# The last two weight tiles in alternating halves, and the last attention pair between the output product's chunks

## Chip, cores and metric

One Trainium2 chip, one program on its 8 cores. Each core computes 64 of the 512 tokens of the output. The metric is device time in microseconds (us) of the slowest core.

## What is computed

One decoder layer on x (512 tokens, 2048 wide). RWKV-7 time mixing and forgetting attention share an input and an output projection; an MLP, a gated per-layer input and a final norm follow.

```python
u = rmsnorm(x, norm_mix)
z = u @ w_in                          # r, k, v, three small groups | fq, fk, fv, ff
y_rw  = rwkv7_mixer(shifted(z[..., :N_SHIFT]), ...)     # 16 heads of 64
y_fox = fox_mixer(fq, fk, fv, ff + b_f, q_norm, k_norm) # 16 heads of 64, causal, with decay
h = x + concatenate([y_rw, y_fox]) @ w_out
h = h + square(relu(rmsnorm(h, norm_mlp) @ w_ff1)) @ w_ff2
h = h + sigmoid(rmsnorm(h, norm_ple) @ w_ple_gate) * (p @ w_ple_proj)
out = rmsnorm(h, norm_final)
```

## The kernel before

Everything is in float32; the input product splits x and the weights in a high and a low part. Each engine runs a list of its own, in order, and waits on semaphores.

**Input product.** The columns of w_in that are needed for all tokens come in NT = 34 tiles of 128 (TILES); the last four are fk and fv of the attention pairs 6 and 7, so tile 32 is fk 7 and tile 33 is fv 7. A tile is taken in two halves of UK = 8 slices of x_all; a half is a unit, 68 in all. For a unit SP loads w_raw (three buffers), ScalarE writes w_hi (L934), GpSimd w_lo (L1487), and TensorE makes three matmuls for each slice (L814 to L816) into acc, of which there are two banks. VectorE's evict (L1383) multiplies a finished tile by rstd and frees its bank.

**Hooks.** After each slice TensorE calls side(n), n counting the slices from 0 to 543; the lists of ScalarE and VectorE run over the same n, and n goes on to ALL_HOOKS. The steps of the two mixers are laid on these hooks. An attention pair has 29 steps from hook FOX[i]: square of fk (0), sums of squares (3, L745), root and reciprocal (4 to 8), kh (9), logits (13, L749, L750), maximum and exponential (14 to 17), transposes of fv (18), scaled probabilities (19), their transposes (23), heads (27, L768) and their copy to fox_out (28). FOX[7] is 528, so pair 7 runs from the last tile's first slice to hook 556. The time mixing's closing steps stand at hooks 507 to 522: VectorE's last ones wait for y_weighed, which GpSimd signals in L1483 and L1485, between units 66 and 67 of its own list, once unit_done is 66.

**Chunks.** The products after the mixers take their weights in 162 chunks of 1 MB: 16 of w_out, 2 of w_ple, 64 of w_ff1, 64 of w_ff2, 16 of w_gate. RING = 19 slots lie in memory that earlier stages free: 2 spare ones, 3 of the features, 3 of the algebra (after the last scan), 8 in x_all (q = 8 to 15, two slices each), 3 in the tile weights' buffers. SP issues them in order. A slot in x_all is free when the last tile has read its two slices:

```python
for q in X_SLOTS:
    sp.wait_ge(sg("x_spent"), past("x_spent") + q - X_SLOTS[0] + 1)
    chunk(q)
sp.wait_ge(sg("unit_done"), 2 * NT)
for q in W_SLOTS:
    chunk(q)
sp.wait_ge(sg("side_done"), 2)
```

Behind side_done (ScalarE and VectorE at the end of their hooks, pair 7's heads included) come x_own, pT and the chunks from q = 19, each when the chunk that held its slot is done. TensorE multiplies a chunk in L905. The chunks of w_out stand in the order k = 8 to 14 (attention pairs 0 to 6), 0 to 7 (time mixing), 15 (pair 7). TensorE starts them when all of fox_taken, 16, is there.

Of the kernel before, what the change touches and what calls it, by code (L numbers as in the profile page):

```python
# [26 lines left out]
KT = D // P  # L27
HD = 64
DR = 1024
NPAIR = DR // P  # L30
# [21 lines left out]
TILES = ["xwa", "ff"] + [None] * (4 * NPAIR)  # L52
# [5 lines left out]
NT = len(TILES)  # L58
UK = KT // 2
HOOKS = KT  # L60

LEVELS = 3
U_STEP = LEVELS + 12
SCANS = 9
FEATURE_STEPS, FOX_STEPS = 27, 29
# [17 lines left out]

FOX = []
for _i in range(NPAIR):
    _at = max([HOOKS * (TILES.index(("fk", _i)) + 1), HOOKS * TILES.index(("fv", _i))] + [_r + FOX_STEPS for _r in FOX[-1:]])
    while meets(_at):
        _at += 1  # L90
    FOX.append(_at)
# [28 lines left out]
GATE_TAKEN, BONUS, BONUS_TAKEN, Y_DONE = (Y_BEGIN + _n for _n in (7, 9, 10, 15))  # L120
ALL_HOOKS = max(HOOKS * NT, Y_DONE + 1, FOX[-1] + FOX_STEPS)
HC = NC // 2


def algebra_at(i, n):
# [80 lines left out]
def build(nc, xT, x_own, pT, par_in, wa_in, w_tiles, w_first, g2, w_out, w_ff1, w_ff2, w_gate, w_ple, norm_final, consts, amask_in, valid_in, out):  # L206
# [3 lines left out]
    def sg(name):  # L210
        name = AGAIN.get(name, (name, 0))[0]
        if name not in sems:
            sems[name] = ctx.enter_context(nc.semaphore(name))
        return sems[name]
# [156 lines left out]
    u = relu  # L371
# [12 lines left out]
    acc = bank[6:8]  # L384
# [70 lines left out]
    with nc.Block() as block:  # L455

        @block.sync
        def _(sp):
            sp.dma_start(par[:, :], par_in).then_inc(sg("par_landed"), 16)
            sp.dma_start(x_near[:, :, :], xT[:, :, T - OWN - 1:T]).then_inc(sg("near_landed"), 16)  # L460

            for k in range(KT):
                if k >= F_RAW:
                    sp.wait_ge(sg("first_done"), k - F_RAW + 1)
                sp.dma_start(f_raw[k % F_RAW][:, :], w_first[k]).then_inc(sg(f"first_landed{k % F_RAW}"), 16)
                if k in WINDOW_AT:
                    m = WINDOW_AT.index(k)
                    sp.dma_start(x_raw[:, 2 * m:2 * m + 2, :], xT[:, 2 * m:2 * m + 2, :]).then_inc(sg(f"x_landed{m}"), 16)
                if k == KT - 5:
                    sp.dma_start(cst[:, :], consts).then_inc(sg("const_landed"), 16)  # L470

            def chunk(q):

                if q >= RING:
                    sp.wait_ge(sg("c_done"), q - RING + 1)
                sp.dma_start(c_raw[q % RING][:, :], chunks[q][3]).then_inc(sg(landed(q)[0]), 16)


            for n in range(2 * NT):
                if n - 2 > 0:  # L480
                    sp.wait_ge(sg("w_split"), n - 2)
                sp.dma_start(w_raw[:, n % 3, :, :], w_tiles[n // 2, :, n % 2 * UK:(n % 2 + 1) * UK, :]).then_inc(sg(f"w_landed{n % 3}"), 16)
                if n == 2:
                    for dst, src in ((amask[:, :], amask_in), (lora_w[:, :], wa_in)):
                        sp.dma_start(dst, src).then_inc(sg("side_landed"), 16)
                    sp.wait_ge(sg("token_sums_done"), 1)
                    sp.dma_start(valid[:, :], valid_in).then_inc(sg("valid_landed"), 16)
                if n in (NT, NT + 4):
                    chunk((n - NT) // 4)
                if n == 2 * NT - 7:  # L490
                    sp.wait_ge(sg("features_ready"), NPAIR)
                    sp.wait_ge(sg("v_turned"), 2 * NPAIR)
                    for q in FEATURE_SLOTS:
                        chunk(q)
                if n == 2 * NT - 6:

                    sp.wait_ge(sg("q_done"), 10 * NPAIR - 6)
                    for dst, src in ((g2a[:, :], g2[0, 0:P, :]), (g2b[:, :], g2[0, P:GATE, :])):
                        sp.dma_start(dst, src).then_inc(sg("g2_landed"), 16)

            sp.wait_ge(sg("y_taken"), NPAIR)
            for q in ALG_SLOTS:
# [8 lines that stand above are left out]
            for g in range(2):  # L511
                sp.dma_start(h[heads[g], :], x_own[:, g * HALF:(g + 1) * HALF]).then_inc(sg("own_landed"), 16)
            sp.dma_start(p_raw[:, :, :], pT).then_inc(sg("own_landed"), 16)
            for q in range(RING, NQ):
                chunk(q)
                if q == RING + last_of[("ple", 0)]:
                    for g in range(2):
                        sp.dma_start(nf[heads[g], :], norm_final[:, g * HALF:(g + 1) * HALF].broadcast_to([OWN, HALF])).then_inc(
                            sg("final_gain_landed"), 16)
            for j in range(2):  # L520
                sp.wait_ge(sg("out_ready"), past("out_ready") + j + 1)
                for g in range(2):
                    f = slice(g * HALF + j * BANK, g * HALF + (j + 1) * BANK)
                    sp.dma_start(out[:, f], u[heads[g], j * BANK:(j + 1) * BANK]).then_inc(sg("out_stored"), 16)
            sp.wait_ge(sg("out_stored"), past("out_stored") + 64)

        @block.tensor
        def _(pe):
# [271 lines left out]
                    fox(i, n - FOX[i])  # L800

            pe.wait_ge(sg("x_lo"), KT)
            for g in range(NT):
                for a in range(2):
                    pe.wait_ge(sg("w_split"), 2 * g + a + 1)
                    if a == 0:
                        if g - 1 > 0:
                            pe.wait_ge(sg("acc_taken"), g - 1)
                    if g == 1:
                        pe.wait_ge(sg("mean_square_ready"), 1)  # L810
                    for k in range(UK):
                        kt = a * UK + k
                        wh, wl = w_hi[:, a, k, :], w_lo[:, a, k, :]
                        mm(acc[g % 2][:, :], wh, x_all[:, kt, 0, :], start=kt == 0, stop=False)  # L814
                        mm(acc[g % 2][:, :], wh, x_all[:, kt, 1, :], start=False, stop=False)  # L815
                        last = mm(acc[g % 2][:, :], wl, x_all[:, kt, 0, :], start=False, stop=kt == KT - 1)  # L816
                        if k == UK - 1:
                            last.then_inc(sg("unit_done"), 1)
                        if g == NT - 1 and kt % 2:
                            if k == UK - 1:  # L820
                                pe.wait_ge(sg("unit_done"), 2 * g + a + 1)
                                pe.sem_inc(sg("x_spent"), 1)
                            else:
                                last.then_inc(sg("x_spent"), 1)
                        side(g * HOOKS + kt)
            for n in range(HOOKS * NT, ALL_HOOKS):
                side(n)


            pe.wait_ge(sg("fox_taken"), 2 * NPAIR)  # L830


            def turn_rows(m):

# [20 lines left out]
            def turn_hidden(g):  # L855

                for j in range(2):
                    pe.wait_ge(sg("relu_done"), past("relu_done") + 2 * g + j + 1)
                    pe.wait_ge(sg("operand_gained"), past("operand_gained") + 2)
                    if g:  # L860
                        pe.wait_ge(sg("hidden_squared"), past("hidden_squared") + 2 * g - 1 + j)
                    for b in range(4):
                        at = j * BANK + b * P
                        last = nc.tensor.transpose(bank[4 + j][:, b * P:(b + 1) * P], relu[:, at:at + P], ident)
                    last.then_inc(sg("hidden_turned"), 1)
# [7 lines left out]
                j, at = part_of(k)  # L873
                return hid[:, k // KT, j, at, :] if what == "ff2" else act_op[:, j, at, :]

            for q, (what, g, k, _) in enumerate(chunks):
                pair = PAIR_OF[(what, g)]
                if what == "out" and q in starts:
                    pe.wait_ge(sg("y_taken"), NPAIR)
                if what == "out" and k == 0:  # L880
                    pe.wait_ge(sg("y_finished"), past("y_finished") + 1)
                if what == "ple" and q in starts:
# [30 lines left out]
                    sum_squares(what == "gate")  # L913
                if what in ("ff1", "ff2") and (what, g) != ("ff1", 0) and k == (blocks[2] if what == "ff1" else 2):
                    turn_hidden(g - 1 if what == "ff1" else FF // D - 1)
            sum_squares(2)

        @block.scalar
# [199 lines left out]
        def _(dve):  # L1118
# [241 lines left out]

            def evict(g):

                dve.wait_ge(sg("unit_done"), 2 * g + 2)
                tile = TILES[g]
                r = slice(0, P)
                if tile == "xwa":
# [20 lines left out]
            for n in range(ALL_HOOKS):  # L1387
# [19 lines left out]
                for i in range(NPAIR):  # L1407
# [3 lines left out]
                    for m in algebra_at(i, n):  # L1411
                        algebra(i, m)
                    fox(i, n - FOX[i])
                if n % HOOKS == HOOKS - 1 and n // HOOKS < NT:
                    evict(n // HOOKS)

            dve.wait_ge(sg("y_taken"), NPAIR)
            dve.wait_ge(sg("heads_done"), NPAIR)
# [136 lines left out]
```

## Time and profile before

| | us |
|---|---|
| median of 3 runs | 1235.76 |
| fastest and slowest of them | 1233.89, 1298.66 |
| profiled execution | 1227.16 |
| its span on the slowest core (core 7) | 1225.4 |
| TensorE busy in it | 1010.9 (82%) |

The profile is of one execution, so its times of events belong to the 1227.16 us. All rows are of core 7. Times of events count from the span's start. PE is TensorE, PEld its weight loads, DVE VectorE, ACT ScalarE, POOL GpSimd, SP the queue that issues the loads.

### The profile page before, as it was taken

To read this page: it belongs to the slowest core of one execution; us is meant where nothing else is said; L and a number is where in the kernel's file an instruction comes from. 1 tells how busy PE (TensorE), PEld (TensorE's weight loads), DVE (VectorE), ACT (ScalarE), POOL (GpSimd) and SP (SyncE) were. 2 spreads that over 40 slices of the span, in tenths; PEclk is the share of its full clock that TensorE was granted. 3 is DMA by queue.
4 is the path that set the end of the run, shared out by engine and by line. 5 is a ranking of instruction groups with operands and counts; after the bars stand their busy time and mean duration, and the time that the engine had idled before them with its cause. 6 is when DMAs were issued, how large, how long until landed. Compare 5 with 4: busy or idle time off the path is not lost.

```text
span 1225.4 us, 23150 instructions; the slowest of 8 cores (1216.0 to 1225.4 us)
## 1 busy us (share of the span) xinstructions
PE 1010.9 (82%) x10356; PEld 595.2 (49%) x10356; DVE 426.1 (35%) x822; ACT 268.7 (22%) x446; POOL 170.6 (14%) x80
## 2 busy tenths in 40 slices
PE   4789899999999999999999988966666666666664
PEld 1238677776777776777777664321111111211121
DVE  2508647456575748366565331100000000000011
ACT  2414433343324242342422131000000000000001
POOL 0013322222222222222123120000000000000000
PEclk9899999999999999999999988999999999999998
DMA  8983211111121311111142429999999999999994
GB/s 258 336 277 104 86 50 58 53 54 60 47 105 37 105 54 53 53 63 48 49 137 78 145 78 309 338 329 350 342 346 340 336 344 338 343 347 334 346 345 176
DMA packets 41345, 234.42 MB, mean 191 GB/s; under 512 B 6384, under 2 KB 6640, under 8 KB 18336
## 3 DMA queue, kind: packets, MB, share of 16 engines
q1 hardware_dynamic: 41248, 232.95, 56.3%
q8 instruction: 82, 1.34, 0.4%
q14 instruction: 15, 0.12, 0.1%
HBM read 232.41 MB, written 0.52 MB: 190 GB/s over the span
## 4 chain that ended last, share of the span: by engine, by line
PE 48%; DMA 38%; DVE 7%; ACT 3%; issue 2%; SPq 1%; POOL 0%; DVEq 0%; ACTq 0%
DMA c_raw<-w_ff 27%; PE bank L550 11%; PE bank L814 10%; PE bank L816 8%; PE bank L815 8%; DMA c_raw<-w_gate 5%; PE bank L905 5%; DMA f_raw<-w_first 4%; DMA w_raw<-w_tiles 2%; DVE x L1261 1%; PE bank L768 1%; PE bank L750 1%; PE bank L595 1%; DVE rf L1344 1%; DVE rn L1233 1%
## 5 line engine op out<-in xcount | busy, mean ns | idle before, releaser
L1487 POOL TENSOR_TENSOR w_lo<-w_raw,w_hi 128x1024 fp32r<-128x1024 f32 x68 | 164.9, 2426 | 549.1 <-ACT w_hi L934 549.1
L814 PE MATMUL bank<-x_all,w_hi 128*128 128x512 f32 x544 | 240.0, 441 | 0.9 <-POOL w_lo L1487 0.8
L816 PE MATMUL bank<-x_all,w_lo 128*128 128x512 f32 x544 | 214.9, 395 | 0.0
L815 PE MATMUL bank<-x_all,w_hi 128*128 128x512 f32 x544 | 214.7, 395 | 0.0
L905 PE MATMUL bank<-c_raw,act_op 128*64 128x512 f32 x640 | 153.0, 602 | 73.3 <-DMA c_raw<-w_ff 59.3
L905 PE MATMUL bank<-c_raw,hid 128*64 128x512 f32 x512 | 126.9, 616 | 70.2 <-DMA c_raw<-w_ff 69.2
L1425 DVE TENSOR_TENSOR h<-bank,h 128x512 f32<-128x512 f32 x4 | 2.8, 692 | 405.0 <-PE bank L905 404.8
L905 PEld LDWEIGHTS bank<-c_raw,act_op 128*64 128x64 f32 x640 | 42.7, 136 | 179.2 <-DMA c_raw<-w_ff 89.0
L814 PEld LDWEIGHTS bank<-x_all,w_hi 128*128 128x128 f32 x544 | 103.0, 189 | 42.0 <-issue 16.6
L905 PEld LDWEIGHTS bank<-c_raw,hid 128*64 128x64 f32 x512 | 37.6, 138 | 158.8 <-issue 157.0
L816 PEld LDWEIGHTS bank<-x_all,w_lo 128*128 128x128 f32 x544 | 103.1, 189 | 23.4
L815 PEld LDWEIGHTS bank<-x_all,w_hi 128*128 128x128 f32 x544 | 103.6, 190 | 20.4 <-issue 4.6
L934 ACT ACTIVATE w_hi<-w_raw 128x1024 fp32r<-128x1024 f32 x68 | 71.9, 1058 | 142.5 <-PE bank L816 114.6
L539 PE MATMUL bank<-f_raw,x_near 128*64 128x512 f32 (+1 forms) x192 | 42.9, 591 | 30.9 <-DMA f_raw<-w_first 30.8
L1088 ACT ACTIVATE relu<-h 128x512 f32<-128x512 f32 x6 | 3.8, 630 | 218.2 <-DVE h L1425 216.6
L539 PEld LDWEIGHTS bank<-f_raw,x_near 128*64 128x64 f32 x192 | 14.7, 155 | 67.2 <-issue 38.8
L550 PE MATMUL bank<-pm,nt 64*64 64x64 f32 x1280 | 46.3, 221 | 0.0
L550 PE MATMUL bank<-qm,ptm 64*64 64x64 f32 x1248 | 45.8, 221 | 0.0
L550 PEld LDWEIGHTS bank<-pm,nt 64*64 64x64 f32 x1280 | 41.1, 134 | 7.3 <-issue 7.2
L1297 DVE TENSOR_TENSOR qm<-bank,cst 128x256 f32<-128x256 f32 x80 | 33.4, 423 | 32.4 <-PE bank L550 31.2
L550 PEld LDWEIGHTS bank<-qm,ptm 64*64 64x64 f32 x1248 | 40.7, 134 | 7.5 <-issue 7.3
L1306 DVE TENSOR_TENSOR pm<-pm,bank 128x256 f32<-128x256 f32 x64 | 26.7, 418 | 48.3 <-PE bank L550 48.2
(253 smaller groups left out, 1142.4 us busy)
## 6 DMA issues: line engine op xcount, KB each, us to landing
c_raw<-w_ff SPq DMA_DIRECT2D x128, 1024.0 KB, 33.3
w_raw<-w_tiles SPq DMA_DIRECT2D x68, 512.0 KB, 3.6
f_raw<-w_first SPq DMA_DIRECT2D x16, 1104.0 KB, 24.1
c_raw<-w_out SPq DMA_DIRECT2D x16, 1024.0 KB, 9.3
c_raw<-w_gate SPq DMA_DIRECT2D x16, 1024.0 KB, 33.3
x_raw<-xT SPq DMA_DIRECT2D x8, 512.0 KB, 21.2
c_raw<-w_ple SPq DMA_DIRECT2D x2, 1024.0 KB, 18.0
cst<-consts SPq DMA_DIRECT2D x1, 1384.0 KB, 28.9
```

The lines of the kernel that those rows point to most:

```text
L539: mm(bank[n][ph, 0:width], a, f[:, c0:c0 + width], start=k == 0, stop=k == KT - 1, skip_group_check=True)
L550: return mm(b[o, at:at + C], lhs(i), rhs(i), start=True, stop=True, skip_group_check=True)
L595: mm(s[4][:, :], lora_w[0:64, i * P:(i + 1) * P], tx[0:64, :], start=True, stop=True).then_inc(sg("decay_done"), 1)
L750: mm(s[4][:, :], const(C_CSEL + i * P, P, slice(0, 2 * NPAIR)), c16[:, :], start=False, stop=True).then_inc(sg("logits_done"), 1)
L814: mm(acc[g % 2][:, :], wh, x_all[:, kt, 0, :], start=kt == 0, stop=False)
L815: mm(acc[g % 2][:, :], wh, x_all[:, kt, 1, :], start=False, stop=False)
L816: last = mm(acc[g % 2][:, :], wl, x_all[:, kt, 0, :], start=False, stop=kt == KT - 1)
L905: last = mm(bank[pair + j][ph, :], a, c_raw[q % RING][:, f], start=q in starts, stop=q in ends, skip_group_check=True)
L934: A(w_hi[:, u % 2, :, :], w_raw[:, u % 3, :, :], ACT.Copy).then_inc(sg("w_hi_ready"), 1)
L1297: V.tensor_tensor(qm[:, cs, :], f_left, by_chunk(C_LVT + lv * C, HC), ALU.mult).then_inc(sg("q_taken"), 1)
L1306: V.tensor_tensor(pm[:, cs, :], pm[:, cs, :], f_right, ALU.add).then_inc(sg("p_added"), 1)
L1487: G.tensor_tensor(w_lo[:, n % 2, :, :], w_raw[:, n % 3, :, :], w_hi[:, n % 2, :, :].bitcast(F32), ALU.subtract).then_inc(sg("w_split"), 1)
```

## The change

The order of the units becomes a list: the last two tiles are taken as first half of tile 32, first half of tile 33, second half of 32, second half of 33. The loads, the waits and the evictions follow that list. FOX[7] becomes 536, so pair 7's steps start with the last unit. The body of the loop over the chunks becomes a function weights(q); its first seven calls (w_out k = 8 to 14) stand after the hooks FOX[7] + 9, 11, 14, 16, 19, 21 and 24 of TensorE's list, and ask for the heads of pairs 0 to 6 only; the wait for pair 7's moves to chunk k = 15.

```diff
+UNITS = [(g, a) for g in range(NT - 2) for a in range(2)] + [(g, a) for a in range(2) for g in (NT - 2, NT - 1)]
+TILE_DONE = {g: UNITS.index((g, 1)) + 1 for g in range(NT)}
...
-    _at = max([HOOKS * (TILES.index(("fk", _i)) + 1), HOOKS * TILES.index(("fv", _i))] + [_r + FOX_STEPS for _r in FOX[-1:]])
+    _at = max([UK * TILE_DONE[TILES.index(("fk", _i))], HOOKS * TILES.index(("fv", _i))] + [_r + FOX_STEPS for _r in FOX[-1:]])
...
+OUT_AT = [FOX[-1] + _n for _n in (9, 11, 14, 16, 19, 21, 24)]
...
-                sp.dma_start(w_raw[:, n % 3, :, :], w_tiles[n // 2, :, n % 2 * UK:(n % 2 + 1) * UK, :]).then_inc(sg(f"w_landed{n % 3}"), 16)
+                tile, a = UNITS[n]
+                sp.dma_start(w_raw[:, n % 3, :, :], w_tiles[tile, :, a * UK:(a + 1) * UK, :]).then_inc(sg(f"w_landed{n % 3}"), 16)
...
-            for g in range(NT):
-                for a in range(2):
-                    pe.wait_ge(sg("w_split"), 2 * g + a + 1)
+            for u, (g, a) in enumerate(UNITS):
+                pe.wait_ge(sg("w_split"), u + 1)
...
-                        side(g * HOOKS + kt)
-            for n in range(HOOKS * NT, ALL_HOOKS):
-                side(n)
-            pe.wait_ge(sg("fox_taken"), 2 * NPAIR)
+                    side(u * UK + k)
...
-            for q, (what, g, k, _) in enumerate(chunks):
+            def weights(q):
+                what, g, k, _ = chunks[q]
                 pair = PAIR_OF[(what, g)]
                 if what == "out" and q in starts:
                     pe.wait_ge(sg("y_taken"), NPAIR)
+                    pe.wait_ge(sg("fox_taken"), 2 * NPAIR - 2)
+                if what == "out" and k == KT - 1:
+                    pe.wait_ge(sg("fox_taken"), 2 * NPAIR)
...
+            for n in range(HOOKS * NT, ALL_HOOKS):
+                side(n)
+                if n in OUT_AT:
+                    weights(OUT_AT.index(n))
+            for q in range(len(OUT_AT), NQ):
+                weights(q)
...
-                dve.wait_ge(sg("unit_done"), 2 * g + 2)
+                dve.wait_ge(sg("unit_done"), TILE_DONE[g])
...
-                if n % HOOKS == HOOKS - 1 and n // HOOKS < NT:
-                    evict(n // HOOKS)
+                if (n + 1) % UK == 0 and (n + 1) // UK in TILE_DONE.values():
+                    evict(UNITS[n // UK][0])
```

## Rows read from the trace of the kernel before

**Rows 1.** The page's forty slices: what the loads move.

```profile
GB/s 258 336 277 104 86 50 58 53 54 60 47 105 37 105 54 53 53 63 48 49 137 78 145 78 309 338 329 350 342 346 340 336 344 338 343 347 334 346 345 176
```

**Rows 2.** Chain of waits from 620 us: start, length, what.

```profile
800.36 30.91 DMA c_raw<-w_ff
...
1180.41 31.03 DMA c_raw<-w_gate
```

**Rows 3.** Windows of 4 us: five engines' busy time, PEclk, DMA share, GB/s.

```profile
700.00:704.00 4.00, 4.00 (x14) 3.25 (x14) 0.00 (x0) 0.00 (x0) 0.00 (x0) 0.50 0.98 313
...
708.00:712.00 4.00, 4.00 (x14) 2.48 (x13) 1.28 (x2) 1.65 (x3) 0.00 (x0) 0.76 0.02 4
...
748.00:752.00 4.00, 3.45 (x12) 2.10 (x14) 0.00 (x0) 0.43 (x2) 0.00 (x0) 0.50 0.99 311
```

**Rows 4.** Timeline of SP from 692 to 765 us: start, length, issues.

```profile
726.02 8.73 SPq L476 DMA_DIRECT2D c_raw<-w_out  x3
...
735.91 8.33 SPq L476 DMA_DIRECT2D c_raw<-w_out  x5
744.28 1.10 SPq L476 DMA_DIRECT2D c_raw<-w_ple  x2
745.43 0.56 SPq L476 DMA_DIRECT2D c_raw<-w_ff  x1
749.95 1.14 SPq L512 DMA_DIRECT2D h<-x_own  x2
```

**Rows 5.** Windows of 1 us, columns as in rows 3.

```profile
728.00:729.00 1.00, 0.00 (x0) 0.00 (x0) 0.97 (x3) 0.00 (x0) 0.00 (x0) 1.00 0.70 98
...
734.00:735.00 1.00, 1.00 (x6) 0.82 (x5) 1.00 (x2) 0.89 (x1) 0.00 (x0) 1.00 0.09 33
```

**Rows 6.** Issues of 735.8 to 737 and of 745.3 to 746: us to landing.

```profile
c_raw<-w_out SPq DMA_DIRECT2D x1, 1024.0 KB, 8.5
...
c_raw<-w_ple SPq DMA_DIRECT2D x1, 1024.0 KB, 19.3
```

**Rows 7.** Waits of SP's queue, 743 to 755 us: total, times, longest.

```profile
SPq L512 <- ACTq L1076: 4.0, 1, 4.0
```

**Rows 8.** Timeline of TensorE, 716 to 735 us; idle time before in brackets.

```profile
717.97 0.48 PE L814 MATMUL bank<-x_all,w_hi 128*128 128x512 f32 x1
...
719.44 0.40 PE L814 MATMUL bank<-x_all,w_hi 128*128 128x512 f32 x1
...
720.82 1.05 PE L768 MATMUL bank<-prt,vft 128*128 128x128 f32 x8
...
724.47 0.39 PE L814 MATMUL bank<-x_all,w_hi 128*128 128x512 f32 x1
...
730.25 1.94 PE L745 MATMUL bank<-kh,cst 128*128 128x512 f32 x2 [2.90 <-ACT kh L1033]
```

**Rows 9.** The same timeline to 765 us: time mixing's end and pair 7.

```profile
725.72 1.04 POOL L1485 TENSOR_TENSOR yb<-yb,par 128x512 f32<-128x512 f32 x1
...
728.85 0.68 DVE L1383 TENSOR_TENSOR zfk<-bank,rstd 128x512 f32<-128x512 f32 x1
...
730.11 1.04 ACT L934 ACTIVATE w_hi<-w_raw 128x1024 fp32r<-128x1024 f32 x1
...
731.23 2.37 POOL L1487 TENSOR_TENSOR w_lo<-w_raw,w_hi 128x1024 fp32r<-128x1024 f32 x1 [4.47 <-ACT w_hi L934]
...
732.23 0.69 DVE L1340 TENSOR_SCALAR rf<-bank 128x512 f32<-128x512 f32 x1 [2.69 <-PE bank L745]
...
737.03 0.75 DVE L1347 SCALAR_TENSOR_TENSOR kh<-zfk,par,rf 128x512 f32<-128x512 f32 x1
...
740.14 1.02 PE L749 MATMUL bank<-kh,qbd 128*128 128x512 f32 x2
...
744.99 0.72 ACT L1042 ACTIVATE pr<-pr,rinv 128x512 f32<-128x512 f32 x1 [0.23 <-DVE rinv L1359]
```

**Rows 10.** Groups by form, 754 to 800 us: count, busy us, mean ns.

```profile
L905 PE MATMUL bank<-c_raw,yc 128*64 128x512 f32 x64 | 13.9, 592 | 0.0
```

More of the change, by code:

```diff
@@ L802, in _ @@
             pe.wait_ge(sg("x_lo"), KT)
-            for g in range(NT):
-                for a in range(2):
-                    pe.wait_ge(sg("w_split"), 2 * g + a + 1)
[L806 to L816, printed above, removed]
-                        if k == UK - 1:
[L818 to L824, printed above, removed]
-                        side(g * HOOKS + kt)
@@ L826, in _ @@
-            for n in range(HOOKS * NT, ALL_HOOKS):
-                side(n)
-            pe.wait_ge(sg("fox_taken"), 2 * NPAIR)
+            for u, (g, a) in enumerate(UNITS):
+                pe.wait_ge(sg("w_split"), u + 1)
+                if a == 0:
+                    if g - 1 > 0:
+                        pe.wait_ge(sg("acc_taken"), g - 1)
+                if (g, a) == (1, 0):
+                    pe.wait_ge(sg("mean_square_ready"), 1)
+                for k in range(UK):
+                    kt = a * UK + k
+                    wh, wl = w_hi[:, u % 2, k, :], w_lo[:, u % 2, k, :]
+                    mm(acc[g % 2][:, :], wh, x_all[:, kt, 0, :], start=kt == 0, stop=False)
+                    mm(acc[g % 2][:, :], wh, x_all[:, kt, 1, :], start=False, stop=False)
+                    last = mm(acc[g % 2][:, :], wl, x_all[:, kt, 0, :], start=False, stop=kt == KT - 1)
+                    if k == UK - 1:
+                        last.then_inc(sg("unit_done"), 1)
+                    if g == NT - 1 and kt % 2:
+                        if k == UK - 1:
+                            pe.wait_ge(sg("unit_done"), u + 1)
+                            pe.sem_inc(sg("x_spent"), 1)
+                        else:
+                            last.then_inc(sg("x_spent"), 1)
+                    side(u * UK + k)
```

## The prediction

> **What bounds the kernel now.** I read the forty slices of the page first. From about 735 us to the end the core moves some 340 GB/s, and just before that come two thin slices, 145 and 78 GB/s [rows 1]. Then the chain of waits: from 800 us on it is almost nothing but the landing of weight chunks, down to the gate's at 1180 to 1211 us [rows 2]. So the last 450 us are one stream of 1 MB loads that SP issues in order, and TensorE waits for it. The end lies where the stream ends, plus some 14 us of closing steps that the change leaves alone. The question is therefore not how long TensorE works around 740 us, but when the stream starts and whether it ever runs dry.
>
> The windows answer the first half: five windows of 4 us from 708 to 728 move next to nothing, the first of which is shown [rows 3]. SP's timeline tells why [rows 4]. Chunks q = 8 to 15 go into slots that are pairs of slices of x_all, which come free only while the last tile is multiplied: three issues from 726.02 to about 734.4, five from 735.91 to about 743.9, then the three slots of the tile weights, the last (q = 18) at 745.43. Traffic starts some 2.1 us after an issue (726.02; the window of 728 shows a share of 0.70 [rows 5]). The first two chunks are through at about 734.0, as the next window is empty again [rows 5]: 2.9 us each. The stream is continuous from about 734.4 + 2.1 = 736.5. From there a chunk takes 3.28 us: q = 11 lands at 735.91 + 8.5 = 744.4, q = 17, the second of the two w_ple, at 744.8 + 19.3 = 764.1 [rows 4, 6], six chunks in 19.7 us. So the nine chunks q = 10 to 18 are through at 736.5 + 9 x 3.28 = **766.0**. Behind them stand x_own, pT and all chunks from q = 19, which SP holds until both side_done arrive (L510), at 749.95 [rows 4]; what it waits for there is the end of ScalarE's steps [rows 7]. That gate opens 16 us before the backlog is through, so it costs nothing now.
>
> **The change, part by part.** It adds no arithmetic, no byte and no transfer; every term is a time of release.
>
> (a) *Slots 8 to 11.* Tile 33's first half becomes unit 65, hooks 520 to 527, instead of 528 to 535; tile 32's first half has used the same x slices in unit 64. Hooks 520 and 521 take 717.97 to 719.44 [rows 8], and most others a little less: 0.7 us a hook. The old first issue, at 726.02, comes about 0.2 us after hook 529, which starts 0.7 us after 724.47, has ended. So the new ones come after hooks 521, 523, 525 and 527 at 719.6, 721.0, 723.3 and 724.9. The first byte moves at 721.7, and four chunks at 2.9 us end at 733.4. What unit 65 needs is there: at its place, 717.97, TensorE waits for no weights [rows 8], and the bank it takes was freed by tile 31's eviction long before.
>
> (b) *Units 66 and 67.* Now TensorE stands 2.90 us in front of L745 [rows 8], because tile 32's eviction (728.85) is queued on VectorE behind the time mixing's last steps, which wait for GpSimd's L1485 (725.72); ScalarE's w_hi for the last unit (730.11) is queued behind pair 7's square, and GpSimd's w_lo behind w_hi (731.23, 2.37 us) [rows 9]. After the change pair 7's steps start at hook 536, not 528, so no square stands ahead of w_hi: it runs at unit_done 66, about 724.7, and w_lo follows L1485 at 726.8 and ends at 729.2. Unit 66 runs from 724.9 (the wait for its own matmul, 0.4 us, moves into hook 527) for 8 x 0.7 to 730.5, so the weights are there with 1.3 us to spare. Tile 32's eviction and the square, 0.7 us each with their hand-over, end near 732.1, before hook 539's sums at 733.3. With 1 us for these, unit 67 ends at 737.1. The issues of q = 12 to 15 fall at 732.1, 733.5, 735.9 and 737.3, q = 18 by 739. The stream goes on at 732.1 + 2.1 = 734.2, after 0.8 us of nothing, and seven chunks at 3.28 us end at **757.2**.
>
> (c) *Out chunks between pair 7's steps.* Nothing is added; 7 of the 16 chunks move from behind the heads into the pauses. Their operands (pairs 0 to 6) and loads (q = 0 to 7 are issued before 726 us) are long there. The eight chunks of the time mixing's rows, which run at full clock, take 13.9 us [rows 10], 1.74 each; I take 1.7. TensorE earns some 12 us by this, which the stream hides: TensorE waits for loads from 800 us on already [rows 2], and will only do so earlier.
>
> (d) *The gate.* What the moved chunks delay is pair 7, since TensorE takes them in order, and behind pair 7's heads waits SP with x_own and every chunk from q = 19. The sums end at 734.3. From the start of rf to the end of kh the steps take 732.23 to 737.78, 5.55 us [rows 9], and tile 33's eviction (0.69) now falls inside: kh at 740.6. Two chunks fill 737.3 to 740.7. Logits to scaled probabilities take 740.14 to 745.71, 5.57 us [rows 9], and are hidden behind TensorE's own list: logits 2.1, two chunks 3.4, transposes of fv 0.6, two chunks 3.4, transposes of the probabilities 0.65, one chunk 1.7, heads 1.05 at full clock [rows 8], so 740.8 + 12.9 = 753.7. The gate opens at about 753.9, **4 us later** than now, and its loads move at 756.0. The backlog lasts to 757.2, so the gate stays covered, by 1.2 us.
>
> Sum: what follows the gate starts at 757.2 in place of 766.0, **8.8 us earlier**, and the end with it. The profiled execution's 1227.16 us would become 1218; it lies 8.6 us under the median of the shown runs, and a shift of the stream moves both alike, so 1235.76 - 8.8 = **1227 us**. Bounds of the unknown, the new chunks' rate: at the 2.9 us of the first two throughout, the backlog ends at 734.2 + 7 x 2.9 = 754.5 and the gate's 756.0 decides: 10 us. At 3.28 us for all eleven, 757.8: 8 us. I take the mixed value, since each stretch is nearest to its own row.
>
> The trace moves a chunk in 2.9 us while the stream is short and in 3.28 us later [rows 4 to 6]. The Trainium skill (HBM Reference, Access) says that two cores share a memory domain, that a lone stream is measured well above its share, and that with both streaming each gets about 358 GB/s; by that figure an estimate is 2.93 us a chunk, a backlog that ends at 754.7, and 10 us of gain, set by the gate. The trace agrees in kind; its long stretch, some 340 GB/s [rows 1], is under that figure.
>
> **Rivals.** *The gate eats it.* Where pair 7 is late by x us more than worked out, the stream runs dry for x - 1.2; with 6 to 10 us little or nothing is left, 1232 to 1236. For it: TensorE alternates between chunks and steps seven times, with 1.2 us of cover. Against: every duration in (d) but the chunk's comes from a row.
>
> *The clock, and slower.* TensorE's granted clock is at its lower level, 0.50, from 748 to 752 us, after the pauses of pair 7, and also from 700 to 704, where it was busy without a pause [rows 3]. If it falls while chunks and steps alternate, seven chunks cost 1.7 us more each and logits, transposes and heads some 3.5 us: the gate opens 15.4 us later, at 769.3, its loads move at 771.4, and the end lies 5.4 us behind the old: 1241. It decides from a gate at 763.9, 10 us later than worked out. For it: both stretches. Against: the pauses ahead of the clock's fall at 748 are those that the chunks now fill, and the same chunks soon run at full clock in the trace.
>
> *Half of it.* If the low weights of unit 67 come some 6 us late, as they do now, slots 12 to 15 come no earlier and only (a) remains: four chunks are through at 733.4, the other seven run from 737.3 + 2.1 to 762.4: 3.6 us, 1232. *No effect*, since something other than the stream sets the end: against it stands the chain [rows 2]; 1236.
>
> *More.* If all the idle time from 708 to 728 [rows 3] were filled, 20 us: 1216. Nothing frees a slot of x_all before 719 us, so little speaks for it.
>
> **Numbers.** Forecast (1224 to 1230) 0.64; gate 0.14; half 0.09; no effect 0.05; clock 0.04; more 0.04. The range takes in the forecast, half, most of the gate and no effect, and below it the 8.6 us by which executions of one kernel differ here: 1217 to 1237. About 2% (25 us) is what a measurement of this kernel can tell from no change. Faster by over that needs more than the whole idle time: 0.03. Slower by over that needs a gate some 35 us late: 0.02. Within: 0.95.
>
> **What would show it.** Right: four issues between 719 and 725 us, four between 731 and 738; no window from 722 to 757 without traffic, save some tenths; no idle time in front of L745; x_own issued at 754; the first wait of the tail for a landing some 15 us before 800; the same rate in the tail. Wrong: an idle window of the loads around the gate, a clock of 0.50 between 737 and 754, or TensorE waiting at unit 67 for w_lo.

## The result, and the profile after

The median of five runs is 1227.52 us (1224.47 to 1283.66) against 1235.76 us before; the ratio is **0.9934, interval 0.9912 to 0.9956**: 8.2 us less, with 1227 forecast. That is within 2%, and the interval stays clear of 1. In some executions the cores of one die show a lower granted clock; executions that are clearly longer by this are left out of every ratio here, and where few others remain, spans are compared as well: for each pair of cores (0 and 1, and so on) whose granted clock was 0.965 or more on both, the longer of the two spans, and the median over all such pairs of all runs ("pair span").

The two profiled executions do not show this by their totals: 1227.16 before, 1227.52 after, since the one of before lay 8.6 us under its median, and the slowest core is another one, core 0 instead of 7. So events are compared from a common mark, the first of the heads of attention pair 6 (L768, now L774), which neither part of the change can move: 720.82 before, 723.71 after. From this mark to the span's end the two cores take 504.6 and 501.7 us, 2.9 less, and the median of the eight cores 502.5 and 498.6, 3.9 less. So this pair of executions shows where the change acts, but not all of what the timed runs gained; the account of the sum below comes back to this. All rows that follow are of core 0 of the changed kernel; line numbers have moved (L476 is L481, L512 is L518, L745 is L751).

What the loads move in the page's forty slices:

```profile
GB/s 256 334 281 105 87 44 62 53 54 53 53 99 43 105 54 54 53 53 54 53 124 91 94 172 319 344 332 339 345 338 335 340 339 339 339 340 340 340 336 156
```

The chain of waits of the tail (start, length, what):

```profile
794.38 31.85 DMA c_raw<-w_ff
...
1179.68 31.74 DMA c_raw<-w_gate
```

The tail keeps its rate of some 340 GB/s [rows 1]. Counted from the mark, the first of the waits shown starts 8.9 us earlier than before [rows 2], but the last landing comes only 2.9 us earlier. The last thin slice ahead of the stream has grown from 78 to 172 GB/s, the one before it has gone from 145 to 94. SP's timeline (start, length, issues), which answers [rows 4]:

```profile
722.52 0.33 SPq L481 DMA_DIRECT2D c_raw<-w_out  x1
...
734.75 5.40 SPq L481 DMA_DIRECT2D c_raw<-w_out  x4
740.19 1.37 SPq L481 DMA_DIRECT2D c_raw<-w_ple  x2
741.61 0.74 SPq L481 DMA_DIRECT2D c_raw<-w_ff  x1
757.15 1.17 SPq L518 DMA_DIRECT2D h<-x_own  x2
```

Windows of 4 us, columns as in [rows 3]:

```profile
720.00:724.00 4.00, 4.00 (x22) 3.31 (x21) 1.06 (x2) 1.54 (x2) 1.18 (x1) 1.00 0.00 0
724.00:728.00 4.00, 3.85 (x21) 2.99 (x21) 0.00 (x0) 0.82 (x3) 1.61 (x2) 1.00 0.87 264
...
748.00:752.00 4.00, 4.00 (x22) 1.36 (x20) 0.16 (x1) 1.63 (x4) 0.00 (x0) 1.00 0.98 340
...
756.00:760.00 4.00, 4.00 (x22) 1.93 (x24) 0.00 (x0) 0.44 (x2) 0.00 (x0) 1.00 0.97 331
760.00:764.00 4.00, 4.00 (x22) 1.38 (x20) 0.00 (x0) 0.00 (x0) 0.00 (x0) 1.00 0.84 210
```

The loads run from 724.5 on, and the gap that stood at 734 before [rows 5] is gone: from 728 to 738 the thinnest window of 1 us, that at 732, moves 279 GB/s. The 0.8 us of nothing that were forecast, 736.3 to 737.1 when counted from the mark, did not come: the windows there move 287 and 303 GB/s. TensorE's clock stays at its upper level, 0.99 or 1.00, in every window from 712 to 800 us, where 0.50 stood at 748 [rows 3]. The window of 760 to 764 us is thin, as x_own passes there. It passes slowly in the kernel before as well, but with the DMA engines full, a share of 1.03 where 0.84 stands now:

```profile
764.00:768.00 4.00, 4.00 (x22) 1.38 (x20) 0.00 (x0) 0.00 (x0) 0.00 (x0) 1.00 1.03 277
```

The timeline of the steps, which answers [rows 8, 9]:

```profile
723.71 0.49 PE L774 MATMUL bank<-prt,vft 128*128 128x128 f32 x3
...
727.61 1.06 ACT L944 ACTIVATE w_hi<-w_raw 128x1024 fp32r<-128x1024 f32 x1 [2.35 <-PE bank L821]
...
729.60 2.39 POOL L1497 TENSOR_TENSOR w_lo<-w_raw,w_hi 128x1024 fp32r<-128x1024 f32 x1
...
733.19 0.39 PE L819 MATMUL bank<-x_all,w_hi 128*128 128x512 f32 x1
...
735.91 1.02 PE L751 MATMUL bank<-kh,cst 128*128 128x512 f32 x2
...
742.60 0.75 DVE L1357 SCALAR_TENSOR_TENSOR kh<-zfk,par,rf 128x512 f32<-128x512 f32 x1
...
745.69 3.65 PE L909 MATMUL bank<-c_raw,fox_out 128*64 128x512 f32 x16
```

L751 has no bracket: the 2.90 us of idle time are gone. w_lo ends at 731.99, and the last unit starts at 733.19 without waiting for it, 1.2 us later; 1.3 were forecast. From the mark, in us:

| | before | forecast | after |
|---|---|---|---|
| first issue into x_all | +5.2 | -1.2 | -1.2 |
| fifth issue into x_all (q = 12) | +16.8 | +11.3 | +11.0 |
| q = 18 | +24.6 | +18.2 | +17.9 |
| gate (issue of x_own) | +29.1 | +33.1 | +33.4 |

### The profile page after: what moved, and what is told of

Its sections match the earlier page's. It is cut to its first block, busy times and chain, and to the rows that moved or that the text cites. A ratio compares the mean times of both kernels' runs of the same rounds, so it can differ in the third digit from the quotient of the medians.

```text
span 1225.4 us, 23150 instructions; the slowest of 8 cores (1214.4 to 1225.4 us)
## 1 busy us (share of the span) xinstructions
PE 1011.3 (83%) x10356; PEld 595.7 (49%) x10356; DVE 428.9 (35%) x822; ACT 269.0 (22%) x446; POOL 170.6 (14%) x80
## 4 chain that ended last, share of the span: by engine, by line
PE 49%; DMA 38%; DVE 7%; ACT 2%; issue 2%; SPq 1%; POOL 0%; DVEq 0%; ACTq 0%
DMA c_raw<-w_ff 27%; PE bank L556 11%; PE bank L819 10%; PE bank L821 8%; PE bank L820 8%; PE bank L909 5%; DMA c_raw<-w_gate 5%; DMA f_raw<-w_first 4%; DMA w_raw<-w_tiles 2%; DVE x L1271 1%; PE bank L601 1%; PE bank L756 1%; PE bank L755 1%; PE bank L774 1%; DVE rf L1354 1%
## 6 DMA issues: line engine op xcount, KB each, us to landing
c_raw<-w_gate SPq DMA_DIRECT2D x16, 1024.0 KB, 33.1
```

## The experiments

Eleven runs, in three groups, each group on one chip with runs of the kernel before beside it.

**First group: what carries the gain, and what the gate costs.**

e0, the kernel before, unchanged. Expected: 

> The kernel before, unchanged, for a ratio of nothing to itself and a profile taken on the same chip and in the same hour as the experiments. Both theories: ratio 1.000, within 0.003. In its profile the first chunk goes into x_all some 5.2 us after the heads of pair 6 (726.02 against 720.82 in the shown profile), side_done releases x_own 24 us after that issue, and the time from that first issue to the span's end says what the tail costs: 496 to 499 us on the eight cores of the shown profile, about 500 in that of the changed kernel, although the stream theory wants 2.4 us less there than before. Stream theory: the same tail as in the changed kernel's profile here, 502 to 503. Rival (the early chunks slow the tail down): 497 here too.

Ratio 1.0019 (0.9992 to 1.0045); pair span 1225.6, that of the runs beside it 1226.5. From the first issue to the span's end its cores with clocks of 0.976 and 0.978 take 498.4 and 498.5 us: neither the 502 to 503 of the one side nor the 497 of the other. This figure differs by over 3 us between the cores of one profile (496 to 499 in the shown one of before, 495.8 to 499.2 in that of e4 below, 498.7 to 502.9 in the shown one of the changed kernel), so single profiles can't settle 3 us of tail; the question is left to the timed runs.

e1, the alternating halves alone:

```diff
-OUT_AT = [FOX[-1] + _n for _n in (9, 11, 14, 16, 19, 21, 24)]
+OUT_AT = []
```

Expected: 

> The alternating halves and pair 7 at hook 536, but all output chunks behind pair 7's heads. Stream theory (the gain is the earlier release of the slots, the moved chunks earn nothing): slots 8 to 15 come free as in the changed kernel, the gate opens earlier, near 750, the stream stays covered, 1227 us, ratio 0.993. Rival (TensorE's 7 chunks earlier are worth something): 0.996 to 1.000.

One run alone counts (1222.05 us), so there is no interval; the pair span is 1219.5, 7.0 under the kernel before. Its gate opens at 33.2 us after the first issue, only 1.4 us earlier than in the changed kernel and 2.8 later than expected. TensorE pauses between pair 7's steps, as no chunks fill the pauses here; its granted clock falls to 0.50, and the steps take longer. The logits of L755 take 2.08 us, against 1.13 in the changed kernel. A window of 4 us of e1's core 4, then a row of its timeline and one of core 0 of the changed kernel:

```profile
744.00:748.00 4.00, 1.86 (x5) 0.72 (x4) 1.75 (x4) 1.22 (x3) 0.00 (x0) 0.50 0.97 336
```

```profile
740.74 2.08 PE L755 MATMUL bank<-kh,qbd 128*128 128x512 f32 x2 [3.71 <-DVE kh L1357]
...
743.58 1.13 PE L755 MATMUL bank<-kh,qbd 128*128 128x512 f32 x2
```

So the moved chunks fill the pauses and keep the clock up, and they delay the gate by 1.4 us, not by the 12.8 that seven of them take.

e2, the moved chunks alone (old order of units, pair 7 at hook 528):

```diff
-UNITS = [(g, a) for g in range(NT - 2) for a in range(2)] + [(g, a) for a in range(2) for g in (NT - 2, NT - 1)]
+UNITS = [(g, a) for g in range(NT) for a in range(2)]
...
-OUT_AT = [FOX[-1] + _n for _n in (9, 11, 14, 16, 19, 21, 24)]
+OUT_AT = [FOX[-1] + _n for _n in (16, 17, 19, 20, 21, 24, 25)]
```

Expected: 

> The old order of the halves and pair 7 at hook 528, but the first seven output chunks between its steps from hook 544 on. Stream theory: the slots come free as before, the gate opens some 8 us later (near 758) but before the backlog ends at 766, so nothing changes: ratio 1.000. Rival (the chunks carry the gain): 0.993 to 0.996.

Ratio 1.0010 (0.9978 to 1.0043), pair span 1227.25 against 1226.5. The gate opens 9.0 us later than before (32.9 after the first issue, 23.9 before) and still costs nothing: it is covered, as forecast.

e3, twice as many chunks ahead of pair 7's heads:

```diff
-OUT_AT = [FOX[-1] + _n for _n in (9, 11, 14, 16, 19, 21, 24)]
+OUT_AT = [FOX[-1] + _n for _n in (8, 9, 10, 11, 14, 15, 16, 17, 19, 20, 21, 22, 24, 25)]
```

Expected: 

> The changed kernel with 14 output chunks ahead of pair 7's heads in place of 7. Stream theory with the gate's price: seven chunks at 1.74 us put the gate 12 us later, at 766 by the times of the prediction; the backlog ends at 757, so the loads lie idle for some 10 us and the end comes 10 to 11 us later than in the changed kernel: ratio 1.001 to 1.003, with an idle stretch of the loads just ahead of x_own. Rival (the gate costs nothing, as the loads catch up later or TensorE sets the end): 0.993.

Ratio 1.0056 (1.0033 to 1.0080), more than the 1.001 to 1.003 expected; pair span 1230.8, 4.3 above the kernel before and 11.3 above e1. (The changed kernel was not run on this chip; e8 and e9 below put it within 0.7 us of e1's kernel.) SP's timeline and windows of 4 us of core 4 show the dry stretch:

```profile
721.19 17.63 SPq L481 DMA_DIRECT2D c_raw<-w_out  x8
...
740.11 0.63 SPq L481 DMA_DIRECT2D c_raw<-w_ff  x1
767.83 1.16 SPq L518 DMA_DIRECT2D h<-x_own  x2
```

```profile
752.00:756.00 4.00, 4.00 (x22) 1.46 (x20) 0.00 (x0) 0.50 (x1) 0.00 (x0) 1.00 1.00 401
756.00:760.00 4.00, 4.00 (x22) 1.30 (x20) 0.00 (x0) 0.10 (x1) 0.00 (x0) 1.00 0.26 109
760.00:764.00 4.00, 4.00 (x22) 1.42 (x20) 0.00 (x0) 0.60 (x1) 0.00 (x0) 1.00 0.00 0
764.00:768.00 4.00, 4.00 (x24) 1.79 (x22) 0.00 (x0) 0.22 (x1) 0.00 (x0) 1.00 0.00 0
768.00:772.00 4.00, 3.33 (x16) 0.86 (x12) 0.00 (x0) 0.22 (x1) 0.00 (x0) 1.00 0.37 65
```

TensorE is busy all the while and the loads stand still. The backlog of eleven chunks starts to move at 723.0, as the window of 1 us before it is empty, and its last traffic falls between 757.50 and 757.75:

```profile
757.50:757.75 0.25, 0.25 (x4) 0.14 (x2) 0.00 (x0) 0.00 (x0) 0.00 (x0) 1.00 0.08 33
757.75:758.00 0.25, 0.25 (x4) 0.00 (x0) 0.00 (x0) 0.00 (x0) 0.00 (x0) 1.00 0.00 0
```

That is 34.7 us, **3.16 us a chunk**. The loads then stand still for more than 12 us, to about 770.4. This is the price of the gate once it is uncovered.

**Second group: the gate removed, and a step further.**

e4, the changed kernel again. Expected: 

> The changed kernel, unchanged, on the chip and in the hour of the next three. Both theories: ratio to the kernel before 0.991 to 0.996. It is the base of the next three runs; its gate opens 34.6 us after the first issue into x_all and its span ends some 464 to 468 us behind the gate, where e3, whose loads lay idle, needs 463 on every core: so the gate has 1 to 4 us of cover here.

Ratio 0.9973 (0.9923 to 1.0024): the runs that the interval rests on spread from 1222 to 1240 us on this chip, so it says little. Pair spans: 1218.35 against 1225.55, 7.2 less.

e5, the late gate of e3, but four chunks ahead of it in SP's list (e6 has the same edit on the changed kernel):

```diff
+            for q in range(RING, RING + 4):
+                chunk(q)
             sp.wait_ge(sg("side_done"), 2)
...
-            for q in range(RING, NQ):
+            for q in range(RING + 4, NQ):
```

Expected: 

> The late gate of e3 (14 output chunks ahead of pair 7's heads), but SP issues chunks q = 19 to 22 ahead of its wait for side_done; their slots only need the first four chunks done. Stream theory: four chunks are 13 us of load, the gate is late by 12, so the idle stretch is covered and the end comes back to that of the changed kernel: 10 to 11 us less than e3, ratio 0.993 to 0.995. Rival (e3 lost its time on TensorE, by the order of its steps): the time of e3, ratio 1.002 to 1.006.

Ratio 0.9903 (0.9844 to 0.9961), pair span 1217.8 beside 1218.35 of e4: TensorE's order is that of e3, and the loss is gone. It was SP's list, not TensorE's.

e6. Expected: 

> The changed kernel with chunks q = 19 to 22 ahead of the wait for side_done. Stream theory: the gate was covered by 1 to 4 us, so there is nothing to win beyond the ragged loads of x_own at the gate: 0 to 2 us less than the changed kernel, ratio 0.991 to 0.994. Rival (the gate already costs the change several us): 4 us or more less than the changed kernel.

Ratio 0.9923 (0.9862 to 0.9985), pair span 1217.4: 0.95 us under e4. In its profile (core 3) no window of 4 us from 752 to 768 moves less than 336 GB/s, so the thin stretch at the gate is gone; but a difference of this size is hardly clear of the scatter of the runs.

e7, five output chunks at hooks 494 to 502, when their pairs are done and the algebra's last PSUM read has freed banks 2 and 3; their five slots (spare and feature) are filled again ahead of all others:

```diff
-OUT_AT = [FOX[-1] + _n for _n in (9, 11, 14, 16, 19, 21, 24)]
+EARLY = 5
+OUT_AT = [494, 496, 498, 500, 502] + [FOX[-1] + _n for _n in (9, 14)]
...
+    def slot(q):
+        return q if q < EARLY else (q - EARLY) % RING
...
+                if n in (2 * NT - 3, 2 * NT - 2):
+                    for q in (range(EARLY, EARLY + 2) if n == 2 * NT - 3 else range(EARLY + 2, 2 * EARLY)):
+                        chunk(q)
...
                     side(u * UK + k)
+                    if u * UK + k in OUT_AT:
+                        weights(OUT_AT.index(u * UK + k))
```

Expected: 

> The changed kernel with its first five output chunks (pairs 0 to 4) multiplied at hooks 494 to 502, so that the spare and feature slots take q = 5 to 9 before the algebra's slots and those in x_all come free. Stream theory: five chunks, 15.5 us of load, move into the idle time ahead of the x slots, while TensorE's list before them grows by at most 5 x 1.74 = 8.7 us: the end comes 6 to 8 us earlier than in the changed kernel, ratio 0.986 to 0.990. Rival (only the release in x_all counts, as nothing else is idle): 8.7 us later, ratio 0.998 to 1.002.

Median 1219.19 us, ratio **0.9848 (0.9780 to 0.9916)**: faster than the kernel before, whether by over 2% is open. The pair span is 1213.5, 4.9 under e4, where 6 to 8 were expected. SP's timeline of core 4 shows the five new issues, two from 681.56 and three from 689.39. From 680 to 692 us the loads of e4's core 4 move 59 to 164 GB/s, so this is time that stood mostly empty:

```profile
681.56 4.24 SPq L489 DMA_DIRECT2D c_raw<-w_out  x2
687.77 0.33 SPq L496 DMA_DIRECT2D w_raw<-w_tiles  x1
689.39 9.02 SPq L489 DMA_DIRECT2D c_raw<-w_out  x3
```

**Third group: the halves beside the whole change, and the slots held.**

e8, the kernel of e1. Expected: 

> The kernel of e1 (alternating halves, no output chunk ahead of pair 7's heads), here beside the changed kernel on one chip. Stream theory: the same time as the changed kernel within 2 us, ratio 0.992 to 0.996 for both. Rival (the moved chunks carry part of the gain): 3 us or more behind the changed kernel.

e9, the changed kernel. Expected: 

> The changed kernel, unchanged, as the base of the other two on this chip. Both theories: ratio 0.991 to 0.996.

e10, the changed kernel with the early slots held back:

```diff
+            sp.wait_ge(sg("unit_done"), 2 * NT - 1)
             for q in X_SLOTS:
```

Expected: 

> The changed kernel with one wait more: SP holds its issues into x_all until three quarters of the last two tiles are done (unit_done 67), so slots 8 to 11 are taken about 11 us later than they come free, while TensorE's order, its missing stall and the moved chunks stay. Stream theory: the loads start at 730.7 + 2.1 = 732.8 by the times of the prediction, eleven chunks at 2.9 to 3.28 us end at 765 to 769 as in the kernel before (766): ratio 0.999 to 1.003, the whole gain gone. Rival (TensorE's shorter list carries the gain): 0.993.

| | ratio | interval | pair span (before: 1225.6) |
|---|---|---|---|
| e8, halves alone | 0.9937 | 0.9912 to 0.9962 | 1219.0 |
| e9, whole change | 0.9939 | 0.9892 to 0.9986 | 1218.3 |
| e10, slots held | 1.0004 | 0.9978 to 1.0029 | 1227.65 |

The halves alone give what the whole change gives, to 0.7 us. With the slots held the whole gain is gone (the pair span is 2 us above that of the kernel before), though TensorE's list is that of the changed kernel. SP's timeline and a window of 4 us of e10's core 4: the issues come in a row at 734.62 and nothing moves before.

```profile
734.62 6.76 SPq L481 DMA_DIRECT2D c_raw<-w_out  x8
```

```profile
732.00:736.00 4.00, 4.00 (x19) 3.31 (x18) 3.75 (x4) 0.15 (x1) 1.22 (x1) 1.00 0.00 0
```

## Why the prediction held, step by step

- **The stream sets the end.** Shown by e10 and e2: two kernels with the chunks moved, and e10 with TensorE's stall removed as well, take the old time when the slots are taken late.
- **(a) and (b), the times of release.** The first issue was forecast to 0.1 us, the fifth to 0.3, q = 18 to 0.3. The chain of queued operations that held w_lo is resolved as worked out. The 2.1 us from an issue to its first traffic belong to the shown cores: on the other seven of the profile before, the first packet comes 0.9 to 1.0 us after the first issue into x_all.
- **(c), chunks at no price and no gain.** Shown by e2 (1.0010) and by e8 beside e9. In place a chunk took 1.83 us (3.65 for two), not 1.7. Besides, the chunks keep the clock up, as e1 shows.
- **(d), the gate.** It opened 0.3 us later than forecast. But *its cover was over-sized*. By the packets in the trace of the shown core, the 11 MB of the backlog are through 35.9 us after the mark, at 3.19 us a chunk (the forecast 757.2 is 36.4), and the gate's loads, 2.1 us behind their issue, are due at 35.5. Of the 1.2 us of cover about 0.3 is left. The stream does not stop there, but thins out: DMA shares of 0.97 and 0.84 in the two windows from 756 to 764 us are some 0.8 us of lost time, and e6 puts the same at 0.95. So the end of the backlog and the gate's loads come almost level, which is nearly the case that the prediction named as its bound, "the gate's 756.0 decides".
- **The sum.** 8.8 us were forecast; 8.2 (5.4 to 10.9) were measured, and 7.2 and 7.3 by pair spans on two other chips. That forecast and median agree so closely is in part luck. On the two shown cores the 11 MB are through 45.2 us after the mark before, just where the prediction had them (766.0), and 35.9 after: 9.3 less. But core 7 was the latest of its profile. On the median of the eight cores they are through at 43.0 and 35.8, 7.2 less, and some 0.8 of this is lost at the gate. One core's times had been taken for all eight. What of it reaches the end differs between executions: from the mark to the end the median core takes 502.5 us before and 503.8 in e0; with the change it takes 498.6 in the shown profile, but 495.9 in e4 and 496.8 in e9. Why the shown execution is 2 to 3 us longer there is open.
- **The rivals.** The gate does eat gains, at 11.3 us for seven chunks more (e3 against e1), but the change stops just short of it. The clock stayed at its upper level between 737 and 754 us; the argument that the chunks fill the pauses ahead of its fall is borne out by e1, where it falls without them. The first wait of the tail for a landing moved from 800.36 to 794.38, 9 us earlier counted from the mark, not the 15 that were written.
- On memory shared by two cores (the Trainium skill, HBM Reference, Specifications): it gives about 358 GB/s for each of two streaming cores. Here 1.05 MB in 3.19 us are 329 GB/s, and the prediction's 3.28 us are 320: both are under that figure. In e3 the window from 752 to 756 us moves 401 GB/s; whether the neighbour had run dry by then is not shown.

## What to carry to other kernels

When a kernel ends in a stream of loads, cost a reordering by when it frees the slots that the stream waits for, not by the time it saves on the engine that computes; e10 is the check, which keeps the order and holds the slots. Then look for the waits that stand in front of the stream in the issuing queue: seven chunks more of work in front of such a wait cost 11.3 us, as the backlog ended first, and four loads moved ahead of it gave that back. And compare two profiles from a common event and on all cores, not by their totals or by the slowest core of each.

## What was not expected

Filling idle load time with work from elsewhere (e7) paid 4.9 us where 15.5 us of load were moved at a price of at most 8.7 us: each of the five chunks took 1.94 us between the hooks of the time mixing, 9.7 in all, which is 1 of the missing us; where the rest went is not shown.
